# Two lines of a stage share the wait for the last tile of their operand

**Profile.** How to read it: one execution, slowest core, us unless ns; L and a number is a source line. 1 busy time by engine, 2 the same in 40 slices (tenths; PEclk the granted TensorE clock), 3 DMA queues, 4 the chain that set the end, 5 groups by cost and what they waited for, 6 DMA issues and landing times.

```text
span 1216.1 us, 23483 instructions
## 1 busy us (share of the span) xinstructions
PE 1165.4 (96%) x9388; PEld 1134.2 (93%) x9388; DVE 843.6 (69%) x1877; ACT 602.6 (50%) x916; POOL 262.8 (22%) x197
## 2 busy tenths in 40 slices
PE   6999999899999999899999989999999999999995
PEld 6989999899999998899999988888899999999995
DVE  6954444879543469787766799676855877776666
ACT  6445545454455545544444443565454564444453
POOL 1055543000655600000000058800372000000000
PEclk9999999999999999899999999999999999999998
DMA  6742243346423625555445533325454545554551
GB/s 239 186 187 105 105 123 86 140 173 165 184 105 112 162 69 180 191 180 197 167 168 190 208 140 105 139 70 167 160 132 149 178 178 203 178 182 161 189 197 36
DMA packets 47981, 188.08 MB, mean 155 GB/s; under 512 B 20857, under 2 KB 24185, under 8 KB 29313
## 3 DMA queue, kind: packets, MB, share of 16 engines
q1 hardware_dynamic: 47872, 186.58, 46.0%
HBM read 185.50 MB, written 1.06 MB: 153 GB/s over the span
## 4 chain that ended last, share of the span: by engine, by line
PE 81%; DVE 13%; ACT 3%; issue 2%; DMA 1%; SPq 0%; DVEq 0%; ACTq 0%
PE line L1892 50%; PE result L1892 17%; DVE w_lo L1181 4%; PE turn L2016 2%; PE result L2046 2%; PE stat L2046 2%; PE score L1995 1%; PE score L1998 1%; DMA raw<-in_weights 1%; PE score L2178 1%; ACT w_hi L767 1%; DVE prod L1738 1%; DVE prod L1449 0%; DVE best L1737 0%; PE result L2261 0%
## 5 line engine op out<-in xcount | busy, mean ns | idle before, releaser
L750 POOL TENSOR_TENSOR w_lo<-raw,w_hi 128x512 fp32r<-128x512 f32 x184 | 259.0, 1439 | 595.3 <-ACT w_hi L767 595.3
L767 ACT ACTIVATE w_hi<-raw 128x2048 fp32r<-128x2048 f32 (+2 forms) x178 | 321.8, 1809 | 117.4 <-DMA raw<-in_weights 41.0
L1892 PE MATMUL line<-x_hi,w_hi 128*128 128x256 f32 (+1 forms) x1144 | 338.7, 296 | 18.0 <-DVE x_lo L1224 8.9
L1181 DVE TENSOR_TENSOR w_lo<-raw,w_hi 128x512 fp32r<-128x512 f32 (+2 forms) x528 | 326.0, 663 | 5.9 <-ACT w_hi L767 3.0
L1892 PE MATMUL line<-x_hi,w_lo 128*128 128x256 f32 (+1 forms) x1144 | 326.5, 285 | 0.0
L1892 PE MATMUL line<-x_lo,w_hi 128*128 128x256 f32 (+1 forms) x1144 | 326.2, 285 | 0.0
L1892 PEld LDWEIGHTS line<-x_hi,w_hi 128*128 128x128 f32 x1144 | 217.9, 190 | 25.2 <-issue 16.8
L1892 PEld LDWEIGHTS line<-x_lo,w_hi 128*128 128x128 f32 x1144 | 217.4, 190 | 1.6
L1892 PEld LDWEIGHTS line<-x_hi,w_lo 128*128 128x128 f32 x1144 | 218.0, 191 | 0.0
L1892 PE MATMUL line<-y_hi,w_hi 128*128 128x256 f32 (+1 forms) x688 | 203.9, 296 | 3.6 <-DVE y_lo L1232 1.7
L1892 PE MATMUL line<-y_hi,w_lo 128*128 128x256 f32 (+1 forms) x688 | 194.6, 283 | 0.0
(11 more groups left out here) (315 smaller groups left out, 2135.4 us busy)
## 6 DMA issues: line engine op xcount, KB each, us to landing
raw<-in_weights SPq DMA_DIRECT2D x145, 1024.0 KB, 4.8
raw<-in_weights SPq DMA_DIRECT2D x32, 704.0 KB, 4.0
rel<-in_rpb SPq DMA_DIRECT2D x64, 64.0 KB, 6.5
h<-in_tokens SPq DMA_DIRECT2D x2, 544.0 KB, 6.3
raw<-in_weights SPq DMA_DIRECT2D x2, 512.0 KB, 6.1
rbias<-bias_by_distance SPq DMA_DIRECT2D x8, 128.0 KB, 5.4
out<-wide SPq DMA_DIRECT2D x4, 256.0 KB, 2.2
consts<-in_consts SPq DMA_DIRECT2D x1, 832.0 KB, 6.3
```

Source lines behind the costliest of these rows:

```text
L750: pool.tensor_tensor(w_lo[:, u % CUT, at], raw[:, u % RAW, at], w_hi[:, u % CUT, at].bitcast(F32), ALU.subtract).then_inc(lo_pool, 1)
L767: act.activation(w_hi[:, v % CUT, first:n], raw[:, v % RAW, first:n], ACT.Copy).then_inc(hi_cut, 1)
L1181: dve.tensor_tensor(w_lo[:, u % CUT, at], raw[:, u % RAW, at], w_hi[:, u % CUT, at].bitcast(F32), ALU.subtract).then_inc(lo_cut, 1)
L1892: ins = pe.matmul(bank[:, 0:n], stay, move[:, first + k, 0:n], start=(k, m) == (0, 0), stop=(k, m) == (depth - 1, 2))
```

**Starting point.**

| | before |
|---|---|
| time, median of three runs | 1220.14 us |
| profiled execution, its time / its span | 1218.25 us / 1216.1 us |
| granted TensorE clock, mean | 0.993 |
| TensorE busy | 1165.4 us (96%), 9388 matmuls |
| VectorE busy | 843.6 us (69%) |
| ScalarE busy | 602.6 us (50%) |
| GpSimd busy | 262.8 us (22%) |
| chain that ended last | TensorE 81%, VectorE 13%, ScalarE 3% |

**Reference program.**

```python
def hybrid_layer(x, ...):                       # twice, 272 tokens in the first
    h = rms_norm(x, norm_g)
    qa, ka, va, za, qb, kb, vb, zb, ga, gb = split_cols(h @ w_in)
    oa = gqa_attention(rope(rms_norm(qa)), rope(rms_norm(ka)), va) * silu(za)
    ob = neighbourhood_attention(qb, kb, vb, rpb) * silu(zb)
    mixed = sigmoid(ga) * (oa @ w_o_attn) + sigmoid(gb) * (ob @ w_o_na)
    return x + mixed @ w_out

def second_block(x, p, ...):
    h = rms_norm(x, final_norm_g)
    h = h + 0.5 * swiglu(rms_norm(h, ffn1_norm), ffn1_w_in, ffn1_w_out)
    h = h + hybrid_mixer(rms_norm(h, mix_norm), ...)
    h = h + 0.5 * swiglu(rms_norm(h, ffn2_norm), ffn2_w_in, ffn2_w_out)
    h = h + sigmoid(rms_norm(h, ple_norm) @ ple_w_gate) * (p @ ple_w_proj)
    return rms_norm(h, final_norm)

def hybrid_mixer(u, ...):
    gq, gk, gv, gr, ga, dq, dkv, iq, ik, iw, gates = split(u @ w_in)
    o = rms_norm(gla_chunked(gq, gk, gv, log_sigmoid(ga @ alpha_w + alpha_b) / 16)) * silu(gr)
    od = dsa_attention(dq, rms_norm(dkv), iq, ik, iw, rel_bias)     # top 64 keys
    g_gla, g_dsa = split(sigmoid(gates))
    return (g_gla * (o @ gla_w_out) + g_dsa * (od @ dsa_w_out)) @ w_out
```

**Change tried.** A new helper, `two_lines`, runs the first two lines of a stage together: all tiles but the last of the first line, all but the last of the second, then the last tile of the first and of the second. It is used at ten places; norm sums go between the two last tiles or behind them. The last of each layer's turned values (`turn_v(PAIRS)` on TensorE, `v_by_token(PAIRS)` on ScalarE) moves behind the first scores of attention. The `dq` and `mg` lines of the mixer take four banks in turn, and TensorE waits for the `mg` lines to be read before the attention over selected keys.

```diff
+    elif _k[1] in ("dq", "mg"):
+        LINE_BANK.append(_g % 4)
+        if _k == ("mixer", "dq", 0):
+            for _r in (("mixer", "gla", GH - 1, 0), ("mixer", "gla", GH - 1, 1)):
+                _last[2 + RESULT[_r] % 2] = RESULT_READ[_r]
...
# ScalarE, a layer
-            v_by_token(PAIRS)
...
                     exps(jobs[t], JOB[i] + t)
+                if t == 0:
+                    v_by_token(PAIRS)
...
# TensorE
+        def two_lines(keys, n, src=None, depth=KT, first=0, at=(0, KT), ready=None, between=None):
+            src_hi, src_lo = src or x_of[keys[0][0]]
+            def tile(key, bank, here, k):
+                hi, lo = unit(key)
+                for m, (stay, move) in enumerate([(hi, src_hi), (hi, src_lo), (lo, src_hi)]):
+                    ins = pe.matmul(bank[:, 0:n], stay[:, here + k], move[:, first + k, 0:n], start=(k, m) == (0, 0),
+                                    stop=(k, m) == (depth - 1, 2))
+                return ins
+            banks = []
+            for key, here in zip(keys, at):
+                banks.append(line_open(key))
+                for k in range(depth - 1):
+                    if ready and key == keys[0]:
+                        ready(k)
+                    tile(key, banks[-1], here, k)
+            if ready:
+                ready(depth - 1)
+            tile(keys[0], banks[0], at[0], depth - 1).then_inc(line_done, 1)
+            if between:
+                between()
+            tile(keys[1], banks[1], at[1], depth - 1).then_inc(line_done, 1)
...
# a layer: values, then the two output stages
-            turn_v(PAIRS)
-            pe.wait_ge(v_ready, 5 * i + 5)
...
+                if t == 0:
+                    turn_v(PAIRS)
+                if t == 1:
+                    pe.wait_ge(v_ready, 5 * i + 5)
...
+            two_lines([(name, "yb", 0), (name, "yb", 1)], W, y_of[name], PAIRS, PAIRS, (0, PAIRS), ready=...)
+            two_lines([(name, "out", 0), (name, "out", 1)], W, x_of[f"mixed{i}"], ready=x_tile(f"mixed{i}"))
...
# a feed-forward stage
-                    line((name, "gate", j), SEQ, at=0, ready=x_tile(name),
-                         last=(two_norm_sums, lambda: norm_sum(name, SEQ))[f])
+                    two_lines([(name, "gate", j), (name, "up", j)], SEQ, ready=x_tile(name))
+                    if f == 0:
+                        two_norm_sums()
+                    else:
+                        norm_sum(name, SEQ)
...
# the mixer
-        line(("mixer", "low"), SEQ, at=0, ready=x_tile("mixer"), last=lambda: norm_sum("mixer", SEQ))
-        line(("mixer", "ckv"), SEQ, at=KT)
+        two_lines([("mixer", "low"), ("mixer", "ckv")], SEQ, ready=x_tile("mixer"),
+                  between=lambda: norm_sum("mixer", SEQ))
...
+        pe.wait_ge(gate_raw, GATES * DEPTH + KT)
         for i in range(len(DSA_JOBS) + 2):
...
+        two_lines([("mixer", "ys", 0), ("mixer", "ys", 1)], SEQ, (od_hi, od_lo), ready=...)
+        two_lines([("mixer", "mix", 0), ("mixer", "mix", 1)], SEQ, x_of["mixed2"], ready=x_tile("mixed2"))
...
+        two_lines([("embed", "pg", 0), ("embed", "pg", 1)], SEQ, ready=x_tile("embed"),
+                  between=lambda: norm_sum("embed", SEQ))
```

More of the change, by code:

```diff
@@ L2080, in layer @@
                     pair_out(jobs[t - TAIL])
[L2081 to L2085, removed]
+            two_lines([(name, "yb", 0), (name, "yb", 1)], W, y_of[name], PAIRS, PAIRS, (0, PAIRS),
+                      ready=lambda k: pe.wait_ge(y_ready, KT * i + PAIRS + k + 1))
+            for m in range(2, KT):
+                line((name, "yb", m), W, y_of[name], PAIRS, PAIRS, m % 4 * PAIRS)
+            two_lines([(name, "out", 0), (name, "out", 1)], W, x_of[f"mixed{i}"], ready=x_tile(f"mixed{i}"))
+            for m in range(2, KT):
+                line((name, "out", m), W, x_of[f"mixed{i}"])
         pe.wait_ge(set_up, 2)
@@ L2102, in ffn @@
                 if j == 0:
-                    line((name, "gate", j), SEQ, at=0, ready=x_tile(name),
-                         last=(two_norm_sums, lambda: norm_sum(name, SEQ))[f])
+                    two_lines([(name, "gate", j), (name, "up", j)], SEQ, ready=x_tile(name))
[3 more added lines that the diff above has]
+                        norm_sum(name, SEQ)
                 else:
                     line((name, "gate", j), SEQ, at=0)
-                line((name, "up", j), SEQ, at=KT)
+                    line((name, "up", j), SEQ, at=KT)
             for m in range(KT):
@@ L2275, in _ @@
                 dsa_values(i - 2)
[L2276 to L2280, removed]
+        two_lines([("mixer", "ys", 0), ("mixer", "ys", 1)], SEQ, (od_hi, od_lo),
+                  ready=lambda k: pe.wait_ge(od_ready, k + 1))
+        for m in range(2, KT):
+            line(("mixer", "ys", m), SEQ, (od_hi, od_lo))
+        two_lines([("mixer", "mix", 0), ("mixer", "mix", 1)], SEQ, x_of["mixed2"], ready=x_tile("mixed2"))
+        for m in range(2, KT):
+            line(("mixer", "mix", m), SEQ, x_of["mixed2"])
         ffn(1)
@@ L2285, in _ @@
             line(("embed", "pp", m), SEQ, (p_hi, p_lo), 2, 0, 2 * m)
[L2286 to L2290, removed]
+        two_lines([("embed", "pg", 0), ("embed", "pg", 1)], SEQ, ready=x_tile("embed"),
+                  between=lambda: norm_sum("embed", SEQ))
+        for m in range(2, KT):
+            line(("embed", "pg", m), SEQ)
         norm_sum("final1", SEQ)
```

**After the run.** Run time went up by 0.67%.

The changed kernel takes 1231.33 us (median of 11 runs, 1226.27 to 1234.23); the kernel before, run beside it, 1221.27 us (11 runs, 1218.60 to 1226.67). The ratio is 1.0067, 95% interval 1.0052 to 1.0082: slower by 0.67%, about 8 us. The forecast was 1218.6 us in a range of 1214.0 to 1223.5.

A forecast was written before the change was run, and what follows sets the result against it. TensorE, busy for 96% of the span, was taken to set the end, so only its standing time could be won. Sum: 1220.1 - 2.5 - 1.0 + 1.8 + 0.2 = 1218.6 us, range 1214.0 to 1223.5 us.

The forecast's parts named there:

- The four banks "change nothing, since VectorE sets that stage": Mixer's `dq` and `mg` lines: four banks in turn were to change nothing, VectorE setting that stage; no time charged.
- slow matmuls only at the first feed-forward stage: First feed-forward stage: 27 matmuls behind the norm sums take 4.94 us, would need 3.2 us at the rate of 21 in 2.49.
- Attention starts sooner: Attention, both layers: scores no longer wait for the last turned values, removing 1.3 + 0.8 us and issue gaps; 2.5 us won.
- The feed-forward stage keeps 1 us: First feed-forward stage: second line's 21 matmuls fill the 3.0 us wait; operands come 2.5 us later; 1 of 5 us kept.
- The mixer's start costs 1.8 us: Mixer: norm sum comes 2.7 us later, ahead of a VectorE chain TensorE waits for; some slack, so 1.8 us charged.
- The other pairs cost 0.2 us: Remaining places with paired lines: together charged 0.2 us.
- The strongest way to the other side: Slower case: mixer passes on 2.7 us, output stage's 2.5 us not won back, embedding stage's later norm sum adds 1; 1223.8 us.

**Why the prediction was wrong.**

The prediction said 1.5 us faster; the kernel became slower by 0.67%, about 8 us.

**The four banks "change nothing, since VectorE sets that stage": this step failed, and it is the main cause.** With the four banks and their wait taken out of the change, all else left in, the kernel takes 1.0003 of the time before (0.9986 to 1.0019) in place of 1.0067; with the banks alone put into the kernel before it takes 1.0051 (1.0031 to 1.0072). It is true that VectorE sets the choice of the keys. But the change acts earlier too, where the first `dq` line starts. The two banks added to the rotation are those of the attention results, and at that moment they hold the last linear attention head. The line waits 3.4 us for ScalarE to copy and square it, its norm sum on TensorE comes behind the two lines, and 4.0 us are lost up to the last `dq` line (46.57 us against 42.55). The Trainium skill says why such a wait can't just be dropped (PSUM — Partial Sum Buffer, section "PSUM bank collisions raise a hardware error"): access to PSUM is to be guarded by bank and quadrant, or simply by bank, and not by address. The kernel keeps to it, as the trace shows: the line starts at 820.98 us, behind ScalarE's last read of that bank; no run here left the wait out.

The second half of the same step: the attention over selected keys needs the two banks as well, so the change makes TensorE wait until every `mg` line has been read, and the last is read in the middle of the choice of keys. That is wider than the banks need: of the eight lines only two lie in them, and both had been read by 872.74 us, before TensorE began to stand. TensorE stands 3.5 us, and the work that had run beside the choice follows behind it: 2.0 us more up to the output of that attention (92.31 us against 90.30). With the first two `dq` lines alone put back, the kernel takes 1.0028 of the time before, so about 4.8 of the 8 us hang on their bank. Of the rest, the wait for the `mg` lines is the part that the trace shows.

**What the clock adds.** Behind both waits TensorE ran partly at 1.2 GHz: the granted clock was 0.83 and 0.76 in the stretches behind them, 48 matmuls took 7.40 us in place of 5.75, and 24 took 4.26 in place of 2.84. The prediction priced slow matmuls only at the first feed-forward stage, where it hoped to be rid of them; for the banks it had neither waits nor clock. The Trainium skill warns of idle gaps between bursts of matmuls for this reason (TensorE: Matmul & The Clock Gate, section "Why this matters for your kernels"); the trace agrees here with 1.65 and 1.42 us beside the two waits. It is no rule without exception in this case: a wait of 3.3 us in the mixer, for VectorE ahead of the last `gq` line, had 24 matmuls at full clock behind it (3.08 us).

**Attention starts sooner: right, the size too small.** 2.5 us were taken for the later turned values. Alone they give a ratio of 0.9958 (0.9941 to 0.9976), about 5 us, and in the trace of that kernel the first layer's output stage starts 2.45 us sooner and the second layer's last attention lines 3.79 us (419.47 against 423.26 us).

**The feed-forward stage keeps 1 us: wrong.** The 3.0 us wait at the norm sums did go. But from near the end of the second layer's attention to the last 66 matmuls of that feed-forward stage the changed kernel takes 1.0 us longer than before (421.83 to 674.26 us against 423.26 to 674.70). One part of the step held: counted from that attention line, the first line of the output stage ends 2.5 us later (46.53 us against 44.05). What it left out is the order of VectorE's own work: the low weights of the fourth line are cut behind the read of the first line, which needs the norm factor, and with the sum behind both lines TensorE has only one line left to run meanwhile. It waits 2.4 us, and its next 24 matmuls take 4.53 us. How much of the pairs' cost this explains isn't settled: with those weights cut early the wait is gone, but the pairs alone then took 1.0040 of the time before, not less than the 1.0028 without that.

**The mixer's start costs 1.8 us: the size was near, the way to it was not.** The prediction let a norm sum that comes 2.7 us later hold up VectorE's chain, less some slack. The norm sum is 2.7 us later into the stage (5.34 us against 2.61), and VectorE's chain is 2.0 us late. But only 0.5 us of that came through the late sum: TensorE waited 0.8 us for VectorE and started the 24 matmuls ahead of the chain 12.71 us into the stage, before 12.19. The other 1.5 us are those matmuls, 4.57 us against 3.05, at a granted clock of 0.72 against 1.00 from 694 to 700 us. With the banks alone, without any pair, the same 24 matmuls took 4.57 us too, so it isn't shown that the late sum brought the slow clock. That 1.8 came near 2.0 is luck in the larger part.

**The other pairs cost 0.2 us: too small.** From the output of the attention over selected keys to the last lines of the second feed-forward stage the changed kernel takes 174.24 us, before 171.63 us, 2.6 us more; in the first layer's output stage the 2 us won in attention are lost. Some 0.6 us of it is the third line: with two banks it waits for VectorE to read the first, which now ends 21 matmuls later. About 1.8 us is the clock: the 27 matmuls ahead of that wait take 5.21 us at a granted clock of 0.68, where 27 take 3.40 in the next stage. The two are more than 2 us together, as three of the stage's matmuls already ran ahead of this piece. With the pairs put alone into the kernel before they took 3.69 us, and the stage lost 0.5 us. Taken alone, pairs and later sums make the kernel slower by 0.28% (0.13 to 0.44). The strongest way to the other side, 1223.8 us, named the pairs and the norm sums only; the banks were in no term of it.

The three parts taken alone add up to 0.51 + 0.28 - 0.42 = 0.37%, below the 0.67% of the whole, each known to about 0.2% either way; whether the parts make each other worse can't be told from this.

**What to carry to other kernels.**

Before a rotation of buffers is widened, ask for each added buffer who read it last and when: a line that used to run beside that reader now runs behind it. A wait that guards the way back should name only the lines that lie in the shared buffers, and stand ahead of the first write into them; here it named all gate lines and stood ahead of the scores, which have banks of their own (a narrower wait was not run). And when a first result is moved later to fill a gap, follow the engine that consumes it through its own program order: whatever it does behind that result, such as cutting the next weights, moves with it.

**What the runs showed of the hardware.**

A wait of one length is followed by the slow clock in one execution and not in another. In the mixer TensorE waits 3.3 us for VectorE ahead of the last `gq` line, in the kernel before and in the one with the pairs and the low weights cut early alike. In the chain of the kernel before the 24 matmuls behind it are

```profile
715.75 3.05 PE line L1892 x24
```

and in the other

```profile
718.12 5.46 PE line L1894 x24
```

with a granted clock of 1.00 from 715.7 to 718.8 us in the first and 0.50, the lower of the two levels (1.2 GHz), from 718.1 to 723.6 us in the second. The pairs alone don't decide it: the changed kernel has them too, and behind the same wait of 3.3 us its 24 matmuls took 3.08 us. So a single trace can be off by 2.4 us at one such place, and a difference of that size between two traces has to be timed over many runs before it is believed.
